# Block inverse of a gated delta rule: stationary blocks of 32 columns on four array tiles

**Trace summary.** How to read it: one execution, slowest core, us unless ns; L and a number is a source line. 1 busy time by engine, 2 the same in 40 slices (tenths; PEclk the granted TensorE clock), 3 DMA queues, 4 the chain that set the end, 5 groups by cost and what they waited for, 6 DMA issues and landing times.

```text
span 2057.5 us, 25449 instructions
## 1 busy us (share of the span) xinstructions
PE 1984.1 (96%) x10322; PEld 1075.3 (52%) x10322; DVE 742.7 (36%) x2055; ACT 430.6 (21%) x1083; POOL 100.1 (5%) x84
## 2 busy tenths in 40 slices
PE   8999999999999999999999999999999999999997
PEld 7754667885865566886463333333333333333334
DVE  4669566211767666411143221112221122112213
ACT  2161554210143365300132000000000000000003
POOL 0031220000022121000000000000000000000000
PEclk9999999999999999999999999999999999999999
DMA  7633212343453221334958999999999999999992
GB/s 252 246 131 123 83 42 83 123 155 130 160 211 123 83 83 43 123 135 162 356 181 331 428 427 427 433 428 427 430 428 428 430 429 432 430 428 427 427 422 95
DMA packets 98814, 552.22 MB, mean 268 GB/s; under 512 B 8685, under 2 KB 13201, under 8 KB 77714
## 3 DMA queue, kind: packets, MB, share of 16 engines
q1 hardware_dynamic: 98706, 550.66, 66.4%
HBM read 547.43 MB, written 3.21 MB: 268 GB/s over the span
## 4 chain that ended last, share of the span: by engine, by line
PE 81%; DMA 16%; DVE 1%; ACT 1%; issue 1%; SPq 0%; DVEq 0%; ACTq 0%
PE bank L643 28%; DMA region<-w_gate_up_dram 15%; PE bank L1232 14%; PE bank L1264 8%; PE bank L766 6%; PE bank L1006 3%; PE bank L991 3%; PE bank L1175 2%; PE bank L1161 2%; PE bank L1090 1%; PE bank L1219 1%; DMA region<-w_in_dram 1%; PE bank L850 1%; PE bank L907 1%; PE bank L874 1%
## 5 line engine op out<-in xcount | busy, mean ns | idle before, releaser
L643 PE MATMUL bank<-region 128*128 128x256 f32 (+2 forms) x2352 | 609.3, 420 | 8.2 <-DMA region<-w_in_dram 4.4
L643 PEld LDWEIGHTS bank<-region 128*128 128x128 f32 x2352 | 443.3, 192 | 162.9 <-issue 110.4
L1232 PE MATMUL bank<-region 128*64 128x512 f32 x1872 | 415.0, 597 | 25.2 <-DMA region<-w_gate_up_dram 24.4
L1232 PEld LDWEIGHTS bank<-region 128*64 128x64 f32 x1872 | 130.8, 137 | 305.2 <-issue 262.3
L2338 DVE TENSOR_SCALAR region<-bank 128x512 f32<-128x512 f32 x32 | 22.1, 692 | 682.1 <-PE bank L1232 682.1
L1264 PE MATMUL bank<-region 128*64 128x512 f32 x944 | 209.5, 594 | 9.9 <-issue 8.4
L1264 PEld LDWEIGHTS bank<-region 128*64 128x64 f32 x944 | 77.3, 137 | 122.4 <-issue 122.4
L766 PE MATMUL bank<-region 128*128 128x512 f32 x256 | 129.2, 607 | 0.0
L1675 ACT ACTIVATE region<-region 128x512 f32<-128x512 f32 x32 | 20.2, 630 | 513.7 <-DVE region L2338 513.7
L1679 ACT ACTIVATE region<-bank 128x512 f32<-128x512 f32 x32 | 19.1, 597 | 325.6 <-PE bank L1264 325.6
L1836 DVE SCALAR_TENSOR_TENSOR region<-region,layer_mem 128x256 f32<-128x256 f32 x192 | 78.0, 478 | 0.0
(11 more groups left out here) (349 smaller groups left out, 2000.0 us busy)
## 6 DMA issues: line engine op xcount, KB each, us to landing
region<-w_gate_up_dram SPq DMA_DIRECT2D x32, 4096.0 KB, 38.9
region<-w_down_dram SPq DMA_DIRECT2D x59, 2048.0 KB, 34.4
region<-w_gate_up_dram SPq DMA_DIRECT2D x53, 2048.0 KB, 21.5
region<-w_in_dram SPq DMA_DIRECT2D x44, 2048.0 KB, 7.9
layer_mem<-w_gate_up_dram SPq DMA_DIRECT2D x11, 2048.0 KB, 35.4
region<-w_out_dram SPq DMA_DIRECT2D x6, 2048.0 KB, 8.4
layer_mem<-w_down_dram SPq DMA_DIRECT2D x5, 2048.0 KB, 36.3
region<-rows_scratch SPq DMA_DIRECT2D x4, 2048.0 KB, 9.6
```

The lines of the kernel that those rows point to most:

```text
L643: mm = pe.matmul(dst, lhs(k), w(k), start=(k == 0), stop=(k == n_k - 1))
L1232: mm = pe.matmul(pb[g][hf * 64:(hf + 1) * 64, :], XT[:, 2 * (j % 2) + kk, j // 2, :], wj[:, kk, c:c + NB], start=(first and j == 0 and kk ...
```

**Old kernel.**

| what | value |
|---|---|
| median of 3 timed runs | 2059.43 us (2057.35 to 2060.0) |
| span of the profiled execution | 2057.5 us |
| TensorE matmul busy | 1984.1 us, 96% |
| TensorE weight load busy | 1075.3 us, 52% |
| VectorE busy | 742.7 us, 36% |
| ScalarE busy | 430.6 us, 21% |
| GpSimd busy | 100.1 us, 5% |
| TensorE, 195 to 350 us | 154.22 of 155.00 us busy |
| granted clock, 195 to 350 us | 1.00 |

**Computes.**

```python
def chunk_gated_delta(q, k, v, g, beta):
    ...
    L = jnp.where(strict, jnp.einsum('bhncd,bhnmd->bhncm', kb, k) * decay, 0.0)
    eye = jnp.eye(CHUNK, dtype=f32)
    T = lax.linalg.triangular_solve(eye + L, jnp.broadcast_to(eye, L.shape),
                                    left_side=True, lower=True, unit_diagonal=True)
    u = jnp.einsum('bhncm,bhnme->bhnce', T, vb)
    w = jnp.einsum('bhncm,bhnmd->bhncd', T, kb * jnp.exp(g)[..., None])
    ...
```

**Patch.** The stationary matrices of the first level are cut into blocks of 32 columns: 16 products in place of 8 in `block_rows(n, 0)` and in `block_turns`, in turn over four tiles of 64 rows by 32 columns (`quad(c)`). At the second level the number of products stays, but each stationary matrix has 32 columns, and only the 32 by 32 block that the level changes is computed: `block_rows(n, 1)` streams 32 columns in place of 64, ScalarE copies 128 columns in place of 256, and VectorE's update of U is four operations on 32 rows by 64 elements in place of two on 64 rows by 128, that of T two on 32 rows in place of 64.

```diff
@@ -179,6 +179,10 @@
         def part(h):
 
             return slice(h * HALF, (h + 1) * HALF)
+
+        def quad(c):
+
+            return slice(c * 32, (c + 1) * 32)
 
         def unit_cols(ap, h, u, v, odd):
 
@@ -775,22 +779,18 @@
                     else:
                         pe.wait_ge(s("gd_t"), (hb + n) * 2 + 1)
                     for u in range(4):
-                        for h in range(2):
-                            if q == 0:
-                                mm = pe.matmul(pb[h][part(h), u * 32:(u + 1) * 32], Lv[0][part(h), u, part(h)],
-                                               unit_cols(T64, h, u, LOW, 0), start=True, stop=True)
-                            else:
-                                mm = pe.matmul(pb[h][part(h), u * HALF:(u + 1) * HALF], Lv[1][part(h), u, part(h)],
-                                               T64[part(h), u, :], start=True, stop=True)
+                        for c in (0, 2, 1, 3) if q == 0 else (1 - u // 2, 3 - u // 2):
+                            mm = pe.matmul(pb[c // 2][quad(c), u * 32:(u + 1) * 32], Lv[q][part(c // 2), u, quad(c)],
+                                           unit_cols(T64, c // 2, u, LOW + q, 0), start=True, stop=True)
                     mm.then_inc(s("gd_v_ps"), 1)
 
                 def block_turns(n):
 
                     pe.wait_ge(s("gd_vcopy"), (hb + n) * TOP + 1)
                     for u in range(4):
-                        for h in range(2):
-                            mm = pe.matmul(pb[h][part(h), TV_AT + u * 32:TV_AT + (u + 1) * 32], U64[n % 2][part(h), u, :],
-                                           V32[part(h), u, :], start=True, stop=True)
+                        for c in (0, 2, 1, 3):
+                            mm = pe.matmul(pb[c // 2][quad(c), TV_AT + u * 32:TV_AT + (u + 1) * 32],
+                                           U64[n % 2][part(c // 2), u, quad(c % 2)], V32[part(c // 2), u, :], start=True, stop=True)
                     mm.then_inc(s("gd_tv_ps"), 1)
 
                 def block_halves(n):
@@ -799,14 +799,14 @@
                     pe.wait_ge(s("gd_vcopy"), (hb + n) * TOP + 2)
                     pe.wait_ge(s("gd_u"), (hb + n) * TOP + 1)
                     for u in range(4):
-                        for h in range(2):
-                            pe.matmul(pb[h][part(h), VU_AT + u * 32:VU_AT + (u + 1) * 32], V64[part(h), u, :],
-                                      unit_cols(U_n, h, u, LOW + 1, 1), start=True, stop=True)
+                        for c in (u // 2, 2 + u // 2):
+                            pe.matmul(pb[c // 2][quad(c), VU_AT + u * 32:VU_AT + (u + 1) * 32], V32[part(c // 2), u, :],
+                                      unit_cols(U_n, c // 2, u, LOW + 1, 1), start=True, stop=True)
                     for t in range(NT):
                         for d in range(2):
                             u = 2 * d + t
-                            mm = pe.matmul(pb[d][part(d), TV_AT + u * 32:TV_AT + (u + 1) * 32], U_n[part(d), u, :],
-                                           unit_cols(V64, d, u, LOW + 1, 0), start=True, stop=True)
+                            mm = pe.matmul(pb[d][quad(1 + d), TV_AT + u * 32:TV_AT + (u + 1) * 32], U_n[part(d), u, quad(1 - d)],
+                                           V32[part(d), u, :], start=True, stop=True)
                     mm.then_inc(s("gd_tv_ps"), 1)
 
                 def corner_rows(n):
@@ -1452,8 +1452,7 @@
                     act.wait_ge(s("gd_v_ps"), (hb + n) * TOP + q + 1)
                     for h in range(2):
                         rows_of = part(h if q < 2 else 1 - h)
-                        cols = 2 * P if q == 1 else P
-                        last = act.activation(V64_f[rows_of, 0:cols], pb[h][rows_of, 0:cols], ACT.Copy)
+                        last = act.activation(V64_f[rows_of, 0:P], pb[h][rows_of, 0:P], ACT.Copy)
                     last.then_inc(s("gd_vcopy"), 1)
 
                 def uw_copies(n):
@@ -2030,16 +2029,18 @@
                         if q == 0:
                             T_h, ps = both_cols(T64, h, v, 0), unit_ps(pb[h], h, v, TV_AT)
                         else:
-                            T_h = T64[part(h), 2 * h:2 * h + 2, h * 32:(h + 1) * 32]
-                            ps = pb[h][part(h), TV_AT + h * 64:TV_AT + (h + 1) * 64].rearrange("p (t c) -> p t c", t=NT)
+                            T_h = T64[quad(1 + h), 2 * h:2 * h + 2, quad(h)]
+                            ps = pb[h][quad(1 + h), TV_AT + h * 64:TV_AT + (h + 1) * 64].rearrange("p (t c) -> p t c", t=NT)
                         ins = dve.tensor_tensor(T_h, T_h, ps, ALU.subtract)
                     ins.then_inc(s("gd_t"), 1)
 
                 def level_U(n):
                     dve.wait_ge(s("gd_tv_ps"), (hb + n) * 2 + 2)
                     for h in range(2):
-                        U_h = both_cols(U64[n % 2], h, LOW + 1, 1)
-                        ins = dve.tensor_tensor(U_h, U_h, unit_ps(pb[h], h, LOW + 1, VU_AT), ALU.subtract)
+                        for d in range(2):
+                            U_h = U64[n % 2][quad(2 * h + d), 2 * d:2 * d + 2, quad(1 - d)]
+                            ps = pb[h][quad(2 * h + d), VU_AT + d * 64:VU_AT + (d + 1) * 64].rearrange("p (t c) -> p t c", t=NT)
+                            ins = dve.tensor_tensor(U_h, U_h, ps, ALU.subtract)
                     ins.then_inc(s("gd_u"), 1)
 
                 def corner_U(n):
```

**Predicted.** TensorE was taken to bound the kernel where the change acts; 0.76 us saved a step made 12 us over 16 head steps, about three quarters kept, 9 us. Predicted 2051 us, range 2044 to 2062 us.

**After the run.** The kernel now needs 0.92% less time.

The kernel takes 2039.82 us (median of 4 runs, 2039.21 to 2042.77) against 2059.72 us before (4 runs, 2057.35 to 2061.14): 19.90 us less, a ratio of 0.9908 with a 95% interval of 0.9897 to 0.9919. The span of the profiled execution fell by 19.2 us, from 2057.5 to 2038.3 us.

What follows compares the result with a forecast made beforehand.

Steps and rivals of the forecast that it cites:

- That TensorE bounds these stages, so that its instructions' cost is the gain: In each of 16 head steps TensorE's groups follow without a gap, so the matmuls' cost is the step's cost.
- That the first level's 16 instructions become 32 and still take less, at 8.7 ns each as where the kernel already had narrow blocks on four tiles: First level, two groups a step: 16 instructions at 29 ns become 32 at 8.7 ns, 0.44 to 0.27 us each.
- That the second level, on two tiles at a time, issues every 17 ns: Second level, two groups of 16: same count, two 32 column tiles at a time, 17 ns, 0.18 us saved each.
- The last group of 8: Second level, the last 8 instructions of a head step: 0.06 us saved.
- That a quarter be taken off for a turn measured on other shapes: Whole sum: about three quarters of 12 us kept, 9 us, as the turn was measured on 128 row blocks.
- That VectorE's longer update of U fits in its slack, and ScalarE's copies lie off the path: Update of U: two more short VectorE operations, 0.2 to 0.3 us, mostly in slack; ScalarE's smaller copies off the path.
- That blocks on the same 64 rows might not overlap, 2074 us: Strongest opposing case: 32 added instructions cost 29 ns each, 0.93 us a step, 2074 us; chance of slower 0.15.

**Why the kernel became faster, and why by twice what was predicted.**

The prediction was 2051 us, with a range of 2044 to 2062 us. The measured 2039.82 us lies below the range: the gain of 19.9 us is more than twice the 8 to 9 us that were forecast.

**The main cause.** TensorE does the small products of the block inverse in 1.44 us a head step where it took 2.59 us, and 16 steps make 18.4 us of the 19.2 us by which the profiled span fell. Two things make that. First, by the starts of the single instructions in the traces, a tile of the array is held for 32 ns until it takes its next instruction, in place of 58 ns, as the stationary block has 32 columns in place of 64 and no more than 32 columns are streamed. Second, four tiles are at work at once in place of two. With the second level's first group put back to blocks of 64 columns on two tiles, everything else as changed, the kernel took 2045.03 us against 2039.82 us, and that group 0.59 us against 0.27 us. With 64 columns streamed past its blocks of 32, a tile was held for 56 ns, hardly less than by the wide blocks, and yet the group took 0.37 us and not 0.61 us: that part comes from the four tiles. With the same narrow products of the first level in an order that goes through four products on one tile before the next, the kernel took 2053.57 us: 13.8 us depend on the order alone.

The Trainium skill, "TensorE: Matmul & The Clock Gate", section "Step-by-step: what each phase is for", has the time of a weight load go by the stationary operand's columns and not by its rows. The trace agrees: with the same 64 rows and the same stream, 32 columns in place of 64 hold a tile for 32 in place of 58 ns, and narrow blocks on four tiles follow each other as fast with 64 rows, 8.5 ns, as with 128, 8.7 ns. The Trainium skill, "TensorEngine Tiling (Array Packing)", section "Key Properties", has different tiles load and multiply in parallel. The trace agrees here too: 32 instructions take 0.39 us in turn over four tiles and 0.82 us one tile after another.

**That TensorE bounds these stages, so that its instructions' cost is the gain: right.** It was busy for 154.22 of 155 us of the first layer's steps before and for 153.83 after, at a granted clock of 1.00 (2.4 GHz) both times. The two levels put back one at a time cost 7.1 us (2046.93) and 13.2 us (2053.05), together the whole gain of 19.9 us within the spread of the runs.

**That the first level's 16 instructions become 32 and still take less, at 8.7 ns each as where the kernel already had narrow blocks on four tiles: right.** The pitch, the mean time from start to start, is 8.5 ns, (0.46 - 0.196) / 31. The prediction had 0.17 us saved in each group, measured is 0.20 us; the pitch saves 0.17 us, and the rest is a shorter time from the last instruction's start to the next group, 123 in place of 149 ns. Over two groups and 16 steps this is 1 us more.

**That the second level, on two tiles at a time, issues every 17 ns: wrong.** This is the term that was mis-sized. The last of the 16 instructions starts 149 ns after the first, so the pitch is 149 / 15 = 9.9 ns. The prediction saved 0.18 us in each of the two groups of 16; they saved 0.34 and 0.32 us, which over 16 steps is 4.8 us more than forecast. The time for which a product holds its tile, 4 x 8.7 = 35 ns, was nearly right: the starts show 32 ns. Two tiles alone do issue at nearly the forecast rate, too: the last 8 instructions, which have no other tiles behind them, start every 16.4 ns. What failed was the overlap. Units 0 and 1 sit on one pair of tiles and units 2 and 3 on the other, and the 17 ns count each pair as if the other began only after it had ended. The starts fit two equal series, the second 27 ns behind the first, so that all four tiles work at once. The last group of 8 saved 0.09 us where 0.06 us was forecast, 0.5 us over 16 steps, by a shorter time to the next group.

**That a quarter be taken off for a turn measured on other shapes: wrong.** No row spoke for it, and it took about 3 us from a sum of 12.2 us that was already too small. No loss of that kind appeared: 64 rows gave 8.5 ns where the 128 rows had given 8.7 ns, and the groups beside the changed ones keep their old lengths, as the matmuls of the corner, 0.45 us busy for 8 instructions in both kernels.

**That VectorE's longer update of U fits in its slack, and ScalarE's copies lie off the path: right, but for 0.8 us.** The update takes 0.91 in place of 0.58 us, 0.33 us more where 0.2 to 0.3 us was forecast. The slack ahead of the attention's transposes fell from 0.57 to 0.23 us and is not used up; TensorE waits for the update twice, 0.8 us in all. The half stream came with half the copy by ScalarE, and giving both back cost just 1.7 us (2041.48), which the 0.10 us a step by which TensorE's group grew account for by themselves.

**That blocks on the same 64 rows might not overlap, 2074 us: did not happen.** The four tiles are two on each half of the rows, and their pitch of 8.5 ns is no longer than the 8.7 ns of four tiles on all 128 rows. Where the products went one tile after another, a tile on the same 64 rows as the one before started 153 ns after it, with three of that one's instructions still to come, just as a tile on the other rows did.

**What to carry to other kernels.**

Where TensorE's queue is full and the products are small, price a group by two numbers: how long an instruction holds its tile, and how many tiles are at work at once. Here the first was 32 ns with 32 columns both in the stationary block and in the stream, and 56 to 58 ns when either had 64, so cut both. For the second, count the tiles of the products that follow too: one product on each tile in turn gave 8.5 ns, four products on two tiles and then four on the other two 9.9 ns, and four products on one tile before the next 22.7 ns. Twice the instructions on blocks of 32 columns thus took two thirds of the time of blocks of 64. Don't discount a sum without a row that shows the loss. A saving here passed to the end nearly in full only because no other engine was in the way: watch the slack of the engine that follows, which fell to 0.23 us.

**What the runs showed of the hardware that I had not expected.**

- Streaming fewer columns past a wide block is worth nearly nothing: 0.59 against 0.61 us for 16 instructions with 64 stationary columns, though it is worth 0.10 us with 32 (0.27 against 0.37 us).
- Two pairs of tiles of 64 by 32 whose products stand one after the other on the queue are at work together: 16 instructions start within 149 ns, though each tile takes its next only after 32 ns.
- With blocks of 32 columns instructions start every 8.5 ns over four tiles of 64 by 32, with single gaps of 6 to 7 ns, and every 32 ns on one tile. The Trainium skill, "TensorE: Matmul & The Clock Gate", section "Wait — 56ns, not 53.3ns?", states that from start to start it never drops below about 25 ns, however few columns are streamed. On one tile the 32 ns lie above that; over several tiles these runs go far below, and the measurement decides.
- Four vector operations on 32 rows by 64 elements take 0.91 us where two on 64 rows by 128 elements took 0.58 us: half the elements in each direction saved a quarter of the time of one operation (217 against 286 ns).
